# Projections and gates as three rounded products, with the token tiles loaded ahead of the fourth modulation chunk

**Profiler page.** How to read it: one execution, slowest core, us unless ns; L and a number is a source line. 1 busy time by engine, 2 the same in 40 slices (tenths; PEclk the granted TensorE clock), 3 DMA queues, 4 the chain that set the end, 5 groups by cost and what they waited for, 6 DMA issues and landing times.

```text
span 1798.6 us, 19709 instructions
## 1 busy us (share of the span) xinstructions
PE 1639.3 (91%) x6578; PEld 1099.7 (61%) x6578; DVE 1043.3 (58%) x1705; ACT 737.7 (41%) x1131; POOL 496.8 (28%) x463
## 2 busy tenths in 40 slices
PE   7999899899998899899999829989899889999993
PEld 3555456644444554688888715445687658888873
DVE  5678467636564232788888652237400438888883
ACT  2121255410000111588888631135300128888882
POOL 1343520000000010244444352550000004444442
PEclk9999999899999999999999959999899899999997
DMA  9353310124366026499999462121221287999982
GB/s 392 146 212 122 131 57 1 57 85 165 121 228 280 0 99 252 175 375 411 405 416 397 190 271 82 71 94 48 94 94 47 105 339 284 386 371 385 371 325 82
DMA packets 35039, 367.24 MB, mean 204 GB/s; under 512 B 4128, under 2 KB 4256, under 8 KB 15008
## 3 DMA queue, kind: packets, MB, share of 16 engines
q1 hardware_dynamic: 31376, 353.32, 49.9%
q0 software_dynamic: 3600, 13.11, 1.9%
HBM read 345.97 MB, written 20.45 MB: 204 GB/s over the span
## 4 chain that ended last, share of the span: by engine, by line
PE 84%; DVE 7%; POOL 3%; issue 2%; DMA 2%; ACT 1%; SPq 0%; DVEq 0%; POOLq 0%
PE PS L563 15%; PE PS L696 13%; PE PS L830 10%; PE PS L832 10%; PE PS L831 10%; PE PS L712 5%; PE PS L769 5%; PE PS L784 2%; PE PS L650 2%; PE PS L624 2%; PE PS L802 2%; PE PS L522 1%; DVE MX L1529 1%; PE PS L638 1%; PE PS L726 1%
## 5 line engine op out<-in xcount | busy, mean ns | idle before, releaser
L832 PE MATMUL PS<-VS_R,HT_R 128*128 128x512 f32 x768 | 302.0, 393 | 0.0
L1232 ACT ACTIVATE VS_R<-W 128x1024 fp32r<-128x1024 f32 x256 | 265.3, 1064 | 59.7 <-PE PS L832 52.3
L1733 DVE TENSOR_TENSOR W_R<-W,VS_R 128x1024 fp32r<-128x1024 f32 x192 | 241.7, 1300 | 31.1 <-ACT VS_R L1232 29.0
L1950 POOL TENSOR_TENSOR W_R<-W,VS_R 128x1024 fp32r<-128x1024 f32 x64 | 162.1, 2532 | 324.2 <-ACT VS_R L1232 324.2
L563 PE MATMUL PS<-W,HT 128*128 128x512 f32 (+1 forms) x576 | 227.7, 551 | 2.4 <-DVE HT L1425 2.4
L830 PE MATMUL PS<-VS_R,OT_R 128*128 128x512 f32 x512 | 204.0, 398 | 0.0
L831 PE MATMUL PS<-W_R,OT_R 128*128 128x512 f32 x512 | 200.8, 392 | 0.0
L563 PEld LDWEIGHTS PS<-W,HT 128*128 128x128 f32 x576 | 107.5, 190 | 105.5 <-issue 96.1
L832 PEld LDWEIGHTS PS<-VS_R,HT_R 128*128 128x128 f32 x768 | 145.8, 190 | 31.6
L696 PE MATMUL PS<-HT,W 128*128 128x512 f32 (+1 forms) x384 | 141.3, 525 | 3.1 <-issue 3.1
L696 PEld LDWEIGHTS PS<-HT,W 128*128 128x128 f32 x384 | 73.6, 192 | 67.9 <-issue 64.3
(11 more groups left out here) (241 smaller groups left out, 2778.2 us busy)
## 6 DMA issues: line engine op xcount, KB each, us to landing
W<-in_moe_w_gate SPq DMA_DIRECT2D x32, 2048.0 KB, 8.9
W<-in_moe_w_up SPq DMA_DIRECT2D x32, 2048.0 KB, 13.7
QT<-in_moe_w_down SPq DMA_DIRECT2D x16, 2048.0 KB, 9.5
KTM<-in_moe_w_down SPq DMA_DIRECT2D x16, 2048.0 KB, 9.4
W<-in_ada_w SPq DMA_DIRECT2D x11, 2048.0 KB, 9.0
KTM<-in_ada_w SPq DMA_DIRECT2D x7, 2048.0 KB, 7.8
W<-in_w_g SPq DMA_DIRECT2D x6, 2048.0 KB, 7.9
VS<-in_ada_w SPq DMA_DIRECT2D x6, 2048.0 KB, 7.8
```

The source lines that it names most:

```text
L832: last = mm(ps[:, :], xl[:, xs], wh[:, ws], start=False, stop=final)
L1232: fn(HIGH[p], ESLOT[3 * j + x][:, 1024 * p:1024 * (p + 1)], ACT.Copy).then_inc(e("e_high"), 1)
L1733: tt(ELOW[3 * j + x][:, cols], ESLOT[3 * j + x][:, cols], HIGH[p], ALU.subtract).then_inc(e("e_low"), 1)
L1950: gt(ELOW[3 * j + x][:, 3072:4096], ESLOT[3 * j + x][:, 3072:4096], HIGH[3], ALU.subtract).then_inc(e("e_plow"), 1)
```

**Timings so far.**

| | us |
|---|---|
| median of three runs (1799.57 to 1800.78) | 1799.88 |
| the profiled execution, its own time | 1800.45 |
| the profiled execution, span | 1798.6 |
| TensorE matmul busy | 1639.3 (91%) |
| VectorE busy | 1043.3 (58%) |
| ScalarE busy | 737.7 (41%) |
| GpSimd busy | 496.8 (28%) |
| share of TensorE in the chain that ended last | 84% |

**Task.**

```python
for l in range(DEPTH):
    mod = (silu_c @ ada_w[l] + ada_b[l])[:, None, :]
    sh_a, sc_a, g_a, sh_f, sc_f, g_f = jnp.split(mod, N_MOD, axis=-1)
    ...
    h_lat = modulate(rms_norm(x, attn_norm_g[l]), sh_a, sc_a)
    h_ctx = modulate(rms_norm(xc, attn_norm_g[l]), mods_c[0], mods_c[1])
    p_lat = h_lat @ w_in[l]
    p_ctx = h_ctx @ (w_in[l][:, :KV_COLS] if last else w_in[l])
    # MLA keys/queries, differential keys/queries, both attentions, then
    x = x + g_a * merge_branches(p_lat, o_m, o_d, lp, lam_init)
    ...

def merge_branches(p, o_mla, o_diff, lp, lam_init):
    g = jax.nn.sigmoid(p[..., OFF_GATE:].astype(jnp.float32)).astype(p.dtype)
    o_d = rms_norm(o_diff, lp['diff_sub_g']) * (1.0 - lam_init)
    y = (g[..., :D_MODEL] * (o_mla.reshape(B, n, MLA_WIDTH) @ lp['w_o_mla'])
         + g[..., D_MODEL:] * (o_d.reshape(B, n, DIFF_WIDTH) @ lp['w_o_diff']))
    return y @ lp['w_out']
```

**Modification.**

`cq`, `kd`, `qd` and `vd` become three rounded products each, as do the gates. ScalarE writes the rounded (high) weights of a chunk into `KTM` or `QT` in four pieces of 1024 columns; the low parts replace the weights in their slot, two pieces by VectorE and two by GpSimd. The pieces of a chunk are made during the tasks of the kind before. The high part of the hidden rows takes the place of `X`, the low part that of `HT`; `X` is loaded again for the residual (`x_back`), in layer 1 from a copy that is stored first. The gate blocks are split one block ahead (`gate_high`, `gate_low`). The chunks have a new order and new slots, and the modulation work is spread anew: part of layer 1's moves into layer 1's `prep` and `merge`. At the start the token tiles are loaded ahead of `ada3`, which comes in four quarters. Cut to its core:

```diff
@@ -155,17 +155,16 @@
 
     if l == 0:
         order = [(0, f"ada{n}", n) for n in range(4)]
-        order += [(0, "ckv", 0), (0, "ada4", 1), (0, "ada5", 2), (0, "cq", 3), (0, "ada6", 0), (0, "kd", 1), (0, "ada7", 2),
-                  (0, "ada8", 3), (0, "qd", 0), (0, "ada9", 1), (0, "vd", 2), (0, "ada10", 3), (0, "uq", 0), (0, "ukv", 1),
-                  (0, "om", 2), (0, "od", 3), (0, "g0", 0), (0, "g2", 1), (0, "ada11", 4)]
-        order += [(1, f"ada{n}", 5 - n % 2) for n in range(4)]
-        order += [(0, "g1", 0), (0, "g3", 1)]
-        order += [(1, f"ada{n}", 5 - n % 2) for n in range(4, 11)]
-        order += [(0, "out0", 2), (1, "ada11", 4), (0, "out1", 3), (0, "shg", 0), (0, "shu", 1), (0, "shd", 4)]
+        order += [(0, name, s) for name, s in (
+            ("ckv", 0), ("cq", 1), ("ada4", 2), ("kd", 3), ("ada5", 0), ("qd", 2), ("ada6", 1), ("vd", 0), ("ada7", 3), ("uq", 1),
+            ("ada8", 2), ("ukv", 0), ("om", 3), ("od", 2), ("g0", 1), ("g2", 0), ("ada9", 4), ("ada10", 5), ("ada11", 4))]
+        order += [(1, "ada0", 5), (0, "g1", 1), (0, "g3", 0), (1, "ada1", 4), (1, "ada2", 5), (1, "ada3", 4)]
+        order += [(0, "out0", 5), (0, "shd", 4), (0, "back", None), (0, "shg", 1), (0, "out1", 3), (0, "shu", 0)]
         return order
     return [(l, name, s) for name, s in (
-        ("ckv", 0), ("cq", 1), ("kd", 2), ("qd", 3), ("vd", 0), ("uq", 1), ("ukv", 2), ("om", 3), ("od", 0), ("g0", 1), ("g2", 2),
-        ("g1", 4), ("g3", 5), ("out0", 1), ("out1", 2), ("shg", 0), ("shu", 1), ("shd", 4))]
+        ("ckv", 0), ("cq", 1), ("ada4", 2), ("kd", 3), ("ada5", 0), ("qd", 2), ("ada6", 1), ("vd", 0), ("ada7", 3), ("uq", 1),
+        ("ukv", 2), ("om", 3), ("od", 0), ("g0", 1), ("g2", 2), ("ada8", 4), ("ada9", 5), ("ada10", 4), ("g1", 1), ("g3", 2),
+        ("ada11", 5), ("out0", 5), ("shd", 4), ("back", None), ("shg", 1), ("out1", 3), ("shu", 0))]
...
-ADA_PLAN = {"prep": ([(0, n) for n in range(4, 10)], 16, 6),
-            "vd": ([(0, 10)], 1, 16),
-            "merge": ([(0, 11)] + [(1, n) for n in range(12)], 16, 9)}
+ADA_PREP = [[(0, n) for n in range(4, 9)], [(1, n) for n in range(4, 8)]]
+ADA_MERGE = [[(0, n) for n in range(9, 12)] + [(1, n) for n in range(4)], [(1, n) for n in range(8, 12)]]
+PREP_STEPS = [[2] * 4 + [5] * 4 + [4] * 8 + [5] * 4, [2] * 4 + [4] * 2 + [2] * 4 + [4] * 2 + [0] * 4]
+MERGE_STEPS = [[8] * 14 + [0] * 2, [3] * 10 + [2] + [0] * 5]
...
+SPLIT = ("cq", "kd", "qd", "vd")
+DVE_LOWS = (0, 1)
+
+
+def split_pieces(l, i):
+
+
+    nq = TILES if l < DEPTH - 1 else LTILES
+    counts = (TILES, nq, TILES, nq)
+    for kind, n in zip(SPLIT, counts):
+        if i < n:
+            per = 4 // n
+            return [(kind, p) for p in range(per * i, per * (i + 1))]
+        i -= n
+    return []
...
+        XHI = rounded("X")[:, :].rearrange("p (k n) -> p k n", k=KD)
+        XLO = HR[:, :].rearrange("p (k n) -> p k n", k=KD)
+        WHI = [(KR_ if i % 2 == 0 else QR_)[:, :] for i in range(4)]
+        KTD_R = rounded("KTD")
+        GHI = [KTD_R[:, 1024 * j:1024 * (j + 1)].rearrange("p (k n) -> p k n", k=KD) for j in range(2)]
...
+        def first_chunk(eng, n, k):
+
+            if n < 3 or k == KD - 2:
+                chunk(eng, 0, f"ada{n}")
+            elif k % 2 == 0:
+                eng.wait_ge(sem(f"ada3_part{k // 2}"), 16)
...
+        def split_low(eng, name, op, l, kind, p):
+
+            after(eng, "act_wh", (l, kind, p))
+            cols = slice(1024 * p, 1024 * (p + 1))
+            sig(op(low_weight(l, kind)[:, cols], chunk(eng, l, kind)[:, cols], WHI[SPLIT.index(kind)][:, cols], ALU.subtract),
+                name, (l, kind, p))
...
+                for n in range(3):
+                    sums(n)
+                columns(0)
+                columns(1)
+                sums(3)
+                columns(2)
+                columns(3)
...
+            def split_project(l, kind, t):
+
+                key = ("proj", l, kind, t, 0)
+                wh, wl = (x.rearrange("p (k n) -> p k n", k=KD) for x in (WHI[SPLIT.index(kind)], low_weight(l, kind)))
+                after(pe, "act_hth", (l, TILES - 1))
+                after(pe, "dve_htl", (l, t))
+                ps = bank_open(pe, key)
+                xs = slice(t * P, (t + 1) * P)
+                for k in range(KD):
+                    after(pe, "act_wh", (l, kind, k // 2))
+                    after(pe, low_event(k // 2), (l, kind, k // 2))
+                    mm(ps[:, :], XHI[:, k, xs], wh[:, k, :], start=(k == 0), stop=False)
+                    mm(ps[:, :], XHI[:, k, xs], wl[:, k, :], start=False, stop=False)
+                    last = mm(ps[:, :], XLO[:, k, xs], wh[:, k, :], start=False, stop=(k == KD - 1))
...
-                    g = [chunk(pe, l, f"g{b // 4}"), chunk(pe, l, f"g{2 + b // 4}")]
-                    for j, (kk, w, src, c0) in enumerate((
-                            (KD, g[0].rearrange("p (k n) -> p k n", k=KD), HT, c),
-                            (KD, g[1].rearrange("p (k n) -> p k n", k=KD), HT, c),
-                            (4, om, OT[:, 0], b * P), (4, od, OT[:, 1], b * P))):
+                    for j in range(2):
+                        name = f"g{2 * j + b // 4}"
+                        wl = low_weight(l, name).rearrange("p (k n) -> p k n", k=KD)[:, :, c:c + P]
+                        after(pe, "act_gh", (l, b, j))
+                        after(pe, "dve_gl", (l, b, j))
                         key = ("mg", l, b, j)
                         ps = bank_open(pe, key)
-                        for k in range(kk):
-                            last = mm(ps[:, 0:n], w[:, k, c0:c0 + P], src[:, k, 0:n], start=(k == 0), stop=(k == kk - 1))
+                        for k in range(KD):
+                            mm(ps[:, 0:n], GHI[j][:, k, :], XHI[:, k, 0:n], start=(k == 0), stop=False)
+                            mm(ps[:, 0:n], GHI[j][:, k, :], XLO[:, k, 0:n], start=False, stop=False)
+                            last = mm(ps[:, 0:n], wl[:, k, :], XHI[:, k, 0:n], start=False, stop=(k == KD - 1))
                         product(last, key)
-                        chunk_done(l, (f"g{b // 4}", f"g{2 + b // 4}", "om", "od")[j], key)
-                        if l == 0 and b and j < 2:
-                            ada_columns("merge", 2 * (b - 1) + j)
+                        chunk_done(l, name, key)
+                    if b:
+                        for j in range(2):
+                            ada_columns(l, "merge", 2 * (b - 1) + j)
+                    for j, (w, name) in enumerate(((om, "om"), (od, "od"))):
+                        key = ("mg", l, b, 2 + j)
+                        ps = bank_open(pe, key)
+                        for k in range(4):
+                            last = mm(ps[:, 0:n], w[:, k, b * P:(b + 1) * P], OT[:, j, k, 0:n], start=(k == 0), stop=(k == 3))
+                        product(last, key)
+                        chunk_done(l, name, key)
...
+            def x_back(l):
+
+                after(sp, "pe_mg", ("mg", l, KD - 1, 1))
+                for t in range(nq_of(l)):
+                    if l:
+                        src = Xs[t * P:(t + 1) * P, :]
+                    else:
+                        src = A["x"][0, t * P:(t + 1) * P, :] if t < LTILES else A["ctx"][0, (t - LTILES) * P:(t - LTILES + 1) * P, :]
+                    sp.dma_start(X[:, t, :], src).then_inc(sem(f"x_back{t}"), 16)
...
+                if (l, name) == (0, "ada3"):
+                    for p in range(4):
+                        cols = slice(1024 * p, 1024 * (p + 1))
+                        sp.dma_start(SLOTS[s][:, cols], src[:, cols]).then_inc(sem(f"w_loaded{s}" if p == 3 else f"ada3_part{p}"), 16)
+                    return
...
-                    if (cl, name) == (0, "ada3"):
+                    if (cl, name) == (0, "ada2"):
...
+                    if l and f == 0 and t < LTILES:
+                        act.dma_start(Xs[t * P:(t + 1) * P, :], X[:, t, :]).then_inc(sem("x_saved"), 16)
+                if (l, f) == (0, 0):
+                    ada_row(2)
+                    ada_row(3)
...
+                def split_high(kind, p):
+                    c = SPLIT.index(kind)
+                    if c >= 2:
+                        before_kind = SPLIT[c - 2]
+                        after(act, "pe_proj", ("proj", l, before_kind, (TILES if before_kind == "kd" else nq_of(l)) - 1, 0))
+                    cols = slice(1024 * p, 1024 * (p + 1))
+                    sig(fn(WHI[c][:, cols], chunk(act, l, kind)[:, cols], ACT.Copy), "act_wh", (l, kind, p))
+
+                def hidden_high(t):
+                    if t == 0:
+                        after(act, "dve_hT", (l, 0, KD - 2))
+                        after(act, "act_hT", (l, 0, KD - 1))
+                        if l:
+                            act.wait_ge(sem("x_saved"), 16 * LTILES)
+                    xs = slice(t * P, (t + 1) * P)
```

(128 more changed lines are left out.)

46 lines of the change are left out of this document (30 added, 16 removed).

**Outcome.** New time over old: 0.9979, so close to no change.

The changed kernel takes 1798.27 us (median of 20 executions, 1790.07 to 1802.24) against 1800.18 us for the kernel before (20 executions). The ratio is 0.9979, 95% interval 0.9971 to 0.9988: 0.2% faster, where 3.5% was forecast. The profiled execution has a span of 1793.5 us.

The account below looks back on a forecast made before the run. TensorE was taken to bound the kernel where the change acts. Savings of 47, 27, 9 and 2 us gave 85 us gross; less 10, 4 and 8 us, net 63 us, so 1737 us, between 1722 and 1762.

Parts of the forecast that it names:

- forecast 63 us: Whole kernel: net saving, 85 us gross less 10, 4 and 8 us given back, so 1737 us.
- strongest rival: Whole kernel: splits don't overlap; half of 190 us exposed against 85 saved, about 1810 us; chance of slower 0.04.
- TensorE bounds the stages, so shorter products shorten them: Projections: TensorE busy 26.0 of 26.0 us at full clock, so shorter products save time if operands arrive.
- A product falls from 0.87 to 0.66 us, 224 of them save 47 us: Projections of both layers: three rounded products replace one plain float32 product, saving about 0.21 us each, 47 us in all.
- The 7.03 us for sixteen plain records: Plain float32 products of 512 columns: two records of 7.03/16 = 0.44 us each, so 0.87 us a product.
- The gates of layer 0 save 27 us, less a little at the start of the merge: Layer 0 gates: 128 products save 27 us; 4 us given back where merges start on freshly split gates.
- The gates of layer 1 save 9 us, and g1, g3 and the start take 10 us back: Layer 1 gates, 256 columns: 9 us gain, estimated; 8 us lost to g1/g3 loads, 4 us at both layers' merge starts.
- The 8 us for loading the second halves g1 and g3: Layer 1 merge: g1, g3 share slots of g0, g2; 7.9 us to land against some 6 us TensorE work; 8 us lost.
- Stalls of 10 us in the two projection stages, because the pieces run one stage ahead: Projection stages: splits run one stage ahead, but VectorE is 75% busy and GpSimd rotates queries between pieces; 10 us stalls.
- 1.30 us on VectorE and 2.53 us on GpSimd, taken from the experts, as separate prices: Splits: each 1024-column piece needs a subtraction, 1.30 us on VectorE or 2.53 us on GpSimd, beside a ScalarE copy.

**Why the prediction was wrong.**

The main cause: the low halves of the projection weights that GpSimd subtracts reach TensorE too late and slow VectorE beside them. They cost 57.8 us in the two projection stages (144.9 and 122.0 us as changed, 119.1 and 90.0 us with these pieces left out). So of the forecast 63 us only 5 us were left in the profiled execution (1798.6 us before, 1793.5 us after). The time of 1798.3 us is far from the forecast of 1737 us and nearer to its strongest rival of 1810 us, in which half of all splitting stands exposed.

- *TensorE bounds the stages, so shorter products shorten them.* True before (busy 143.8 of 143.8 us) and for the gates, no longer for the projections after: idle for 16 and 23 us, and then slow. With the projections plain and the rest as changed, the kernel took 1778.7 us against 1798.3.
- *A product falls from 0.87 to 0.66 us, 224 of them save 47 us.* Too large by 12 us. The 7.03 us for sixteen plain records hold the longer run of the last one; they start 0.429 us apart, so a product takes 0.86 us. The rounded ones start 0.227 us apart, so three take 0.68 us. That makes 40 us for 224 products. Measured against plain projections in the same kernel, the stages gained 35.3 us with GpSimd's pieces left out.
- *The gates of layer 0 save 27 us, less a little at the start of the merge.* Right in sum: the merge went from 189.0 to 163.4 us. 21.2 us of the 25.6 are less busy time of TensorE and 4.4 us less idle time, which was no term of the sum; at 0.18 us a product the 128 products would give 23 us, an estimate.
- *The gates of layer 1 save 9 us, and g1, g3 and the start take 10 us back.* Near in sum, by terms that cancel: the merge went from 85.5 to 89.7 us, 3 us worse. The 8 us for loading the second halves g1 and g3 were too much: TensorE's wait that ends with the load of g1 is 2.6 us. Not in the sum were a wait of 2.4 us for a modulation sum, 4.2 us of one-column products that were moved there, and a clock of 0.95 instead of 0.99.
- *Stalls of 10 us in the two projection stages, because the pieces run one stage ahead.* This is the step that failed. The waits on GpSimd's pieces were 37.7 us. I had seen that GpSimd rotates queries between its pieces, and by busy time the work does fit: 75.9 us of 144.9. But the place in the queue counts. The last two pieces of a chunk stand behind the root of the stage's last tiles, which needs the projection that TensorE has just ended, and TensorE wants them less than one projection later. So the last pieces run less than one projection ahead, not one stage. With all pieces placed one to two tiles earlier these waits fell to 0.4 us.
- *No term for the clock.* After waits of 8.28, 4.99 or 4.82 us, and others of over 2 us, TensorE was at half its clock, and the next products started 0.43 us apart. The stages ran at 0.91 and 0.89; without GpSimd's pieces, and with as many rounded products, at 0.99 and 1.00. That is the 19.8 us by which TensorE was busy longer for as many products. The strongest rival left the clock out, too.
- *1.30 us on VectorE and 2.53 us on GpSimd, taken from the experts, as separate prices.* They aren't separate: with GpSimd's subtractions beside them, the modulation sums of VectorE took 1106 ns on average in layer 1, and 845 ns without. With the pieces early but still GpSimd's, the kernel stopped at 1774.0 us; early and all VectorE's, it took 1751.4 us. Its span of 1748.9 us is 14 us over what is left without GpSimd's pieces (1734.5 us, below); 12 us of that lie in the two projection stages, 6 us in each.

Without GpSimd's pieces, and less 36.2 us that the experts of layer 1 took longer on the other values which this kernel computes, the span is 1734.5 us, close to the 1737 us of the forecast. That is worked out and not a kernel that ran, and the closeness is in part luck: this kernel has a quarter less gain from the projections than forecast, none of the 10 us of stalls, and leaves out two of four subtractions of each chunk.

**What to carry to other kernels.**

Work that is moved to a helper engine has to be looked up in that engine's queue, not only in its busy share: ask which instruction stands ahead of it and what that one waits for, and put it ahead of everything that depends on the consumer's latest result. A wait of TensorE of a few microseconds is to be priced with the slow products behind it as well, here another half of the waits' length in all (57.8 us for 37.7 us of waits), though single waits of about 1 us left the clock up. A subtraction given to GpSimd isn't free help beside a busy VectorE: when VectorE took all of them the kernel went from 1798.3 to 1768.6 us, and from 1774.0 to 1751.4 us where they stood early in the queues.

**What the runs showed of the hardware.**

- Rounded products of 512 columns start 0.227 us apart at full clock and 0.43 us at half; of 256 columns 0.12 us and 0.21 us. Plain float32 records of 512 columns start 0.429 us apart at full clock, and there are two to a product.
- After the wait of 8.28 us the products were 0.43 us apart for 5.9 us; in layer 0 the granted clock was 0.50, 0.68 and 1.00 in three successive stretches of 6 us, of which only the first had waits. After single waits of 0.97 and 1.16 us it stayed at 1.00.
- With GpSimd's two-input subtractions (2.3 to 2.8 us for 128x1024 as changed, up to 3.4 us with early pieces) beside them, single modulation sums of VectorE took up to 2.9 us, while their median stayed at 0.75 us; with GpSimd's pieces left out the longest took 1.23 us.
